# Second layer, from gB's blocks on: gate, branch and output products as three fp32r products of two parts in place of plain float32

## What was changed

In layer 2 the blocks of gB (8), of both branches (`ab`, 8) and of the output (8) are split into hi and lo. The lo parts take the place of the raw blocks; the hi parts go to places that have come free: columns of `hTb`, `wr_hi` and `wf_hi`. The splits of gB's and the branches' blocks stand in steps 10 to 17, a pair in each, those of the output blocks (`TAIL_SPLITS`) behind the last step. The high part of an even block is made on POOL and of an odd one on ACT (all on ACT for the output blocks), the low part of an even block on POOL and of an odd one on DVE. The gated rows `y1` and the merged rows are split too (ACT hi, DVE lo). The products of gB, the branches and the output row are `mm3`; the first four output blocks are done as one product of 512 columns, the other four as two of 256. The loads of the first four output blocks move from the end of step 12's list to the head of step 11's.

```diff
...
 
+PARTED = W[1, "gB", 0]
+PARTED_AT = {PARTED + 2 * i: 10 + i for i in range(8)}
+TAIL_SPLITS = range(OUT1, OUT1 + 8)
+
 def whole(n):
 
-    return n >= NW and BLOCKS[1][n - NW][0] not in ("vA", "kA", "kB", "vB")
-
-
-for n in range(BEFORE1, LATE1):
+    return NW <= n < PARTED and BLOCKS[1][n - NW][0] not in ("vA", "kA", "kB", "vB")
+
+for n in range(BEFORE1, OUT1):
     if whole(n):
+        continue
+    if n >= PARTED:
+        SPLIT_AT[1].setdefault(PARTED_AT[n - n % 2], []).append(n)
         continue
...
     LOAD_AT[1].setdefault(max(release_step(n), -1), []).append(n)
-LOAD_AT[1][12] += range(OUT1, OUT1 + 4)
+LOAD_AT[1][11] = [*range(OUT1, OUT1 + 4), *LOAD_AT[1][11]]
 BIAS_BUFS = 2
...
         yg = [[at("yg_hi", [P, KC, NB], F32R, 136), at("yg_lo", [P, KC, NB], F32R, 156)],
-              None]
+              [at("y1_hi", [P, KC, P], F32R, 148), at("y1_lo", [P, KC, P], F32R, 188)]]
         mg = [[at("mg0_hi", [P, KC, NB], F32R, 40), at("mg0_lo", [P, KC, NB], F32R, 88)],
-              at("mg1", [P, KC, P], F32, 144)]
+              [at("mg1_hi", [P, KC, P], F32R, 144), at("mg1_lo", [P, KC, P], F32R, 88)]]
         gate = [at(f"gate{i}", [P, NB], F32, 188 + 2.5 * i) for i in range(2)]
         merged = [at("merged0", [P, NB], F32, 193), at("merged1", [P, NB], F32, 60)]
-        y1, z_row, merged_row = [h_f[0][:, :, i * P:i * P + P] for i in (0, 1, 3)]
-        gate_row = [h_f[1][:, :, i * P:i * P + P] for i in (1, 2)]
+        y1, z_row = [h_f[0][:, :, i * P:i * P + P] for i in (0, 1)]
+        merged_row = z_row
+        gate_row = [h_f[1][:, :, i * P:i * P + P] for i in (2, 3)]
         g_row = at("g_row", [P, D], F32, 60)
...
         def hi_engine(n):
-            return "act" if n <= 1 or n in IN_A or n in OUT0_LATE or (n >= BEFORE1 and n % 2) else "pool"
+            return "act" if n <= 1 or n in IN_A or n in OUT0_LATE or (n >= BEFORE1 and n % 2) or n >= OUT1 else "pool"
 
...
                        *(n for n in range(LATE0, BEFORE1) if not whole(n))] + [n for s in sorted(SPLIT_AT[1]) for n in SPLIT_AT[1][s]]
+        SPLIT_ORDER += TAIL_SPLITS
         NTH = {n: i for i, n in enumerate(SPLIT_ORDER)}
...
 
+        def hi_place(n):
+
+            i, j = divmod(n - PARTED, 2)
+            if 8 <= i < 10:
+                return lambda first, count: wf_hi[:, n - OUT1 + first:n - OUT1 + first + count]
+            r = (2, 3, 0, 1)[i % 4] if i < 8 else i - 8
+            if r < 2:
+                return lambda first, count: wr_hi[:, 2 * r + j + first:2 * r + j + first + count]
+            at_ = (2, 0)[r - 2] + j
+            return lambda first, count: hTb[r - 2][:, :, (at_ + first) * P:(at_ + first + count) * P].rearrange(
+                "p k (b c) -> p b k c", b=count)
+
+        def hi_free(eng, n):
+
+            if n < PARTED:
+                return
+            i = (n - PARTED) // 2
+            if i < 2:
+                eng.wait_ge(pj_done, KV1 + 1)
+            elif i < 4:
+                eng.wait_ge(qk_done, OF_LAYER[1][FIRST_B[1]].g)
+            elif i < 8:
+                eng.wait_ge(*used(n - 8))
+            elif i < 10:
+                eng.wait_ge(av_done, END[1])
+            else:
+                eng.wait_ge(*used(n - 12))
+
+        def lo_place(n):
+
+            s = slot(n)
+            return w_lo[:, s:] if s < SLOTS else (wx_lo, None, wy_lo)[s // 4 - SLOTS // 4][:, s % 4:]
+
         def w_side(n, count, k):
...
             s = slot(n)
+            if n >= PARTED:
+                return hi_place(n)(0, count)[:, :, k, :], lo_place(n)[:, 0:count, k, :]
             if s < SLOTS:
...
         def o_psum(l, f):
-            return acc[:, ((0, 1, 6, 7, 5, 4, 6, 7, 5, 4), (6, 7, 0, 1))[l][f], :]
+            if l == 1:
+                return (acc[:, 6, 0:256], acc[:, 6, 256:512], acc[:, 7, 0:256], acc[:, 0, 0:256])[f]
+            return acc[:, (0, 1, 6, 7, 5, 4, 6, 7, 5, 4)[f], :]
 
...
             steps(1)
+            for n in TAIL_SPLITS:
+                split(n)
 
...
             pe.wait_ge(y_done, END[1])
-            pe.wait_ge(g2_out, len(G2))
 
...
                 if c >= 2:
-                    pe.wait_ge(mg_h, KC + c - 1)
+                    pe.wait_ge(mg_l, KC + c - 1)
                 for i in range(2):
...
 
-            def out_row(f, chunks):
-                n = OUT1 + 2 * O_UNITS[1][f][0]
+            def out_row(first, blocks, ps, chunks):
+                n = OUT1 + first
                 if chunks[0] == 0:
-                    pe.wait_ge(*landed(n))
-                    pe.wait_ge(*landed(n + 1))
-                    if f >= 2:
-                        pe.wait_ge(mm_done, 3 * (KC + 4))
+                    for i in range(blocks):
+                        pe.wait_ge(*split_done(n + i))
                 for k in chunks:
-                    pe.wait_ge(mg_h, KC + k // 2 + 1)
-                    mm = pe.matmul(o_psum(1, f)[:, 0:256], mg[1][:, k, :], whole_pair(n, k), start=k == 0, stop=k == KC - 1)
+                    if first == 0:
+                        pe.wait_ge(mg_l, KC + k // 2 + 1)
+                    mm = mm3(ps[:, 0:P * blocks], [v[:, k, :] for v in mg[1]], w_side(n, blocks, k), k == 0, k == KC - 1)
                 return mm
...
                 n = LATE1 + 2 * c
-                pe.wait_ge(*landed(n))
-                pe.wait_ge(*landed(n + 1))
-                pe.wait_ge(zy_done, 2 * HP + 4 * br + 4)
+                pe.wait_ge(*split_done(n))
+                pe.wait_ge(*split_done(n + 1))
+                if (c, br) == (1, 1):
+                    pe.wait_ge(g2_out, len(G2))
+                pe.wait_ge(yg_l, 2 * HP + 4 * br + 4)
                 if c >= 2:
                     pe.wait_ge(mm_done, 3 * (KC + c - 2) + br + 1)
-                for k in range(4):
-                    mm = pe.matmul(branch_psum(c, br), y1[:, 4 * br + k, :], whole_pair(n, 4 * br + k), start=k == 0, stop=k == 3)
+                for k in range(4 * br, 4 * br + 4):
+                    mm = mm3(branch_psum(c, br), [v[:, k, :] for v in yg[1]], w_side(n, 2, k), k == 4 * br, k == 4 * br + 3)
                 mm.then_inc(yo_done, 1)
...
             merge_transposes(2)
-            out_row(0, range(4))
+            out_row(0, 4, acc[:, 6, :], range(4))
             merge_transposes(3)
-            out_row(0, range(4, KC)).then_inc(o_done, 1)
-            for f in range(1, 4):
-                out_row(f, range(KC)).then_inc(o_done, 1)
+            out_row(0, 4, acc[:, 6, :], range(4, KC)).then_inc(o_done, 1)
+            out_row(4, 2, acc[:, 7, :], range(KC)).then_inc(o_done, 1)
+            pe.wait_ge(mm_done, 3 * (KC + 4))
+            out_row(6, 2, acc[:, 0, :], range(KC)).then_inc(o_done, 1)
 
...
                             staged_hi(n)
-                    for n in SPLIT_AT[l].get(s, ()):
-                        split_hi(n)
                     if l == 0:
+                        for n in SPLIT_AT[l].get(s, ()):
+                            split_hi(n)
                         for b in GATED_AT.get(s, ()):
...
                             gated_hi(b)
+                    else:
+                        for b in GATED1_AT.get(s, ()):
+                            gated_row_hi(b)
+                        for n in SPLIT_AT[l].get(s, ()):
+                            split_hi(n)
 
...
 
+            def merged_lo(c):
+                cols = slice(2 * c, 2 * c + 2)
+                dve.wait_ge(mg_h, KC + c + 1)
+                dve.scalar_tensor_tensor(out=mg[1][1][:, cols, :], in0=merge_psum(c).rearrange("p (k s) -> p k s", k=2), scalar=0.5,
+                                         in1=mg[1][0][:, cols, :].bitcast(F32), op0=ALU.mult, op1=ALU.subtract).then_inc(mg_l, 1)
+
+            for n in TAIL_SPLITS[:4]:
+                split_lo(n)
             dve.wait_ge(g2_out, len(G2))
...
                 cols = slice(2 * c, 2 * c + 2)
+                if c == 3:
+                    merged_lo(0)
+                elif c:
+                    split_lo(TAIL_SPLITS[2 * c + 3])
                 for br in range(2):
...
                                   ALU.add).then_inc(mm_done, 1)
+            for c in range(1, 4):
+                merged_lo(c)
             t = QT[1][0]
             for c in range(4):
-                dve.wait_ge(o_done, len(O_UNITS[0]) + c + 1)
+                dve.wait_ge(o_done, len(O_UNITS[0]) + max(c, 1))
                 xv = x_tile(1, t)[:, 256 * c:256 * c + 256]
...
             inverse_root(ROOT1 + 5)
 
...
```

More of the change, by code:

```diff
@@ L339 @@
         GATE_AT[l].setdefault(max(z + 1, last_of_pair(l, "AB"[b // HP], b % HP).i + LAG_Y), []).append(b)
+GATED1_AT = {s + 1: some for s, some in GATE_AT[1].items()}
 GATED_AT = {len(OF_LAYER[0]): (0,), len(OF_LAYER[0]) + 1: (1,), len(OF_LAYER[0]) + 2: (2,), len(OF_LAYER[0]) + 3: (3,)}
@@ L370, in build @@
         wx_raw = at("wx_raw", [P, 4, KC, P], F32, 156)
+        wy_lo = at("wy_lo", [P, 4, KC, P], F32R, 64)
+        wx_lo = at("wx_lo", [P, 4, KC, P], F32R, 156)
+        wr_hi = at("wr_hi", [P, 4, KC, P], F32R, 40)
```

(18 more changed lines are left out.)

## What the kernel has to compute

```python
def reference(x, positions, norm_g, w_in, rel_bias, sinks, w_a_out, w_b_out, w_out, final_g):
    for l in range(DEPTH):                       # DEPTH 2, SEQ 1024, D_MODEL 1024, float32
        h = rmsnorm(x, norm_g[l])
        proj = jnp.einsum('bsd,de->bse', h, w_in[l])
        qa, ka, va, za, qb, kb, vb, zb, ga, gb = jnp.split(proj, split_idx, axis=-1)
        ya = chunked_relbias_attention(...)      # 8 heads of 64, chunks of 64, 8 chunks back, clipped bias
        ya = jnp.einsum('bse,ed->bsd', ya * jax.nn.silu(za), w_a_out[l])
        ...
        yb = sliding_window_sink_gqa(...)        # 8 query heads, 2 key heads, 1 chunk back, a sink logit
        yb = jnp.einsum('bse,ed->bsd', yb * jax.nn.silu(zb), w_b_out[l])
        merged = jax.nn.sigmoid(ga) * ya + jax.nn.sigmoid(gb) * yb
        x = x + jnp.einsum('bsd,de->bse', merged, w_out[l])
    return rmsnorm(x, final_g)
```

## The kernel as it stood

| | |
|---|---|
| time, median of 3 runs | 753.23 us (751.38 to 766.91) |
| the profiled execution | 752.14 us, span 750.2 us |
| spans of the cores | 746.9 to 750.2 us |
| granted TensorE clock of the cores | 0.997 to 0.999 |
| PE busy | 726.6 us (97% of the span) |
| DVE busy | 387.8 us (52%) |
| POOL busy | 356.0 us (47%) |
| ACT busy | 283.0 us (38%) |
| chain that ended last | PE 80%, DVE 11%, ACT 3%, DMA 2%, issue 2% |

### One profiled run, no edit

One profiled execution on the slowest core, in us unless ns is written; L12 is line 12 of the kernel. 1 busy time (PEld: TensorE's weight loads), 2 busy tenths in 40 slices (PEclk: granted clock), 3 DMA queues, 4 the chain that ended last, 5 costly groups with the idle time before them and its releaser, 6 DMA issues.

```text
span 750.2 us, 12425 instructions; the slowest of 8 cores (746.9 to 750.2 us)
## 1 busy us (share of the span) xinstructions
PE 726.6 (97%) x4794; PEld 690.8 (92%) x4794; DVE 387.8 (52%) x935; ACT 283.0 (38%) x679; POOL 356.0 (47%) x311
## 2 busy tenths in 40 slices
PE   8899999999999989999999999999999999999996
PEld 6898999999999889999999999999888899978885
DVE  5874776666788896776511111112156235573422
ACT  5624675655655455454110111011313223443302
POOL 2215876665776356869545441661681016331000
PEclk9999999999999999999999999999999999999999
DMA  8323314311212132122232220323733035597770
GB/s 239 130 80 121 134 49 112 115 35 38 83 20 81 67 114 57 57 57 63 79 85 60 82 85 3 139 85 102 236 113 129 19 103 202 161 313 218 247 247 29
DMA packets 26076, 82.32 MB, mean 110 GB/s; under 512 B 3969, under 2 KB 4737, under 8 KB 26018
## 3 DMA queue, kind: packets, MB, share of 16 engines
q1 hardware_dynamic: 26018, 81.52, 34.4%
HBM read 79.76 MB, written 5.82 MB: 114 GB/s over the span
## 4 chain that ended last, share of the span: by engine, by line
PE 80%; DVE 11%; ACT 3%; DMA 2%; issue 2%; SPq 1%; DVEq 0%; ACTq 0%
PE acc L893 20%; PE acc L895 19%; PE acc L894 19%; PE acc L938 6%; DMA xt<-x 2%; PE acc L1018 2%; PE acc L1005 2%; PE acc L1197 2%; PE acc L1186 2%; DVE pt L1637 1%; PE acc L980 1%; PE acc L981 1%; DVE rc L1585 1%; PE acc L993 1%; DVE xt L1506 1%
## 5 line engine op out<-in xcount | busy, mean ns | idle before, releaser
L893 PE MATMUL acc<-hTb,w_hi 128*128 128x320 f32 x576 | 178.9, 311 | 1.0 <-DVE k L1534 1.0
L895 PE MATMUL acc<-hTb,w_lo 128*128 128x320 f32 x576 | 178.0, 309 | 0.0
L894 PE MATMUL acc<-hTb,w_hi 128*128 128x320 f32 x576 | 178.0, 309 | 0.0
L794 POOL TENSOR_TENSOR w_lo<-w_raw,w_hi 128x1024 fp32r<-128x1024 f32 x60 | 148.4, 2474 | 16.1 <-ACT w_hi L1229 11.8
L788 POOL TENSOR_SCALAR w_hi<-w_raw 128x1024 fp32r<-128x1024 f32 x52 | 57.0, 1096 | 146.6 <-DMA w_raw<-weights 130.3
L893 PEld LDWEIGHTS acc<-hTb,w_hi 128*128 128x128 f32 x576 | 108.2, 188 | 1.3 <-issue 1.3
L894 PEld LDWEIGHTS acc<-hTb,w_hi 128*128 128x128 f32 x576 | 108.2, 188 | 0.0
L895 PEld LDWEIGHTS acc<-hTb,w_lo 128*128 128x128 f32 x576 | 108.1, 188 | 0.0
L893 PE MATMUL acc<-w_hi,hTb 128*128 128x256 f32 (+1 forms) x248 | 76.0, 306 | 0.4 <-DVE qb L1552 0.3
L826 POOL TENSOR_TENSOR bm<-bias,pad_f 128x640 f32<-128x640 f32 (+1 forms) x48 | 75.2, 1568 | 0.9
L842 POOL TENSOR_SCALAR s<-s,small 128x640 f32<-128x640 f32 (+1 forms) x48 | 37.6, 782 | 79.5 <-DVE small L1625 79.2
(11 more groups left out here) (218 smaller groups left out, 1561.1 us busy)
## 6 DMA issues: line engine op xcount, KB each, us to landing
w_raw<-weights SPq DMA_DIRECT2D x94, 512.0 KB, 4.5
wy_raw<-weights SPq DMA_DIRECT2D x12, 512.0 KB, 6.9
bias<-bias_dram SPq DMA_DIRECT2D x16, 320.0 KB, 3.9
xt<-x SPq DMA_DIRECT2D x8, 512.0 KB, 11.8
wo_raw<-weights SPq DMA_DIRECT2D x6, 512.0 KB, 8.2
bias_dram<-ext_dram SPq DMA_DIRECT2D x1, 2560.0 KB
xr<-x SPq DMA_DIRECT2D x5, 512.0 KB, 10.4
wx_raw<-weights SPq DMA_DIRECT2D x4, 512.0 KB, 10.7
```

The lines of the kernel that those rows point to most:

```text
L794: pool.tensor_tensor(lo, raw, hi.bitcast(F32), ALU.subtract).then_inc(lo_pool, 1)
L893: pe.matmul(dst, stat[0], mov[0], start=first, stop=False)
L894: pe.matmul(dst, stat[0], mov[1], start=False, stop=False)
L895: return pe.matmul(dst, stat[1], mov[0], start=False, stop=last)
```

## A guess before measuring

TensorE was taken to bound the kernel: 753.2 us before, less 7 for cheaper products, plus 2.5 for new waits and 0.5 for the merged row's low part, gave about 749 us, range 744.5 to 753.5.

## Measured

Change in run time: +2.5%.

The changed kernel takes 770.74 us (770.29 to 771.74), the kernel before 752.31 us; the ratio is 1.0253 (95% interval 1.0238 to 1.0267). It is slower by 18.4 us, where about 4 us less was forecast (749 us from 753.2 us).

The account below looks back on a forecast made before the run.

Parts of the forecast that it names:

- TensorE bounds the kernel here and runs without a gap: From gB's pieces to the last output product TensorE runs nearly without a gap; the final norm hangs on its last product.
- 96 depth steps get cheaper by 0.08 us, 7 us in all: In gB, branches and output, three fp32r instructions (0.36 us) replace two float32 ones (0.44 us): 7.7 us, taken as 7.
- GpSimd needs 38 us, mostly where it was idle, and ends at about 731 us: GpSimd's high parts (1.10 us) and low parts (2.47 us) from about 686 us, the last just ahead of their use.
- New waits of 2 to 3 us before the first output row: Some splits held by late loads, ScalarE and VectorE taking parts in program order ahead of merging: 2.5 us in the sum.
- Half a microsecond for the merged row's low part: The merged row's own low part, before the output products, adds 0.5 us.
- The strongest way to the other side: At merging pairs 2 and 3, late output blocks hold VectorE, TensorE idles 8 to 10 us: 755 us; no own chance given.

## Looking back

### Why the prediction was wrong

The main cause of the 18.4 us: VectorE is held up by GpSimd. VectorE's low parts and gated-row parts subtract one SBUF tensor from another, and GpSimd's split operations, which read SBUF, hold them up for as long as one of them runs; since VectorE works in program order, the attention sums and the merge that TensorE needs come late. New waits of TensorE (20.0 us) and the lower clock behind them (5.7 us), less the 7.2 us that the products gained, make up the difference. When GpSimd filled the same places for about as long (2.65 us each, against 2.4 to 3.5 us) by writing only, the kernel took 753.5 and 754.3 us in place of 770.7 us, and VectorE's 128x1024 parts took 1.2 us (one 2.06 us) in place of up to 3.4 us. With VectorE's low parts cut to an eighth and GpSimd's whole it took 758.4 us, more than with GpSimd's cut to an eighth and VectorE's whole (753.0 to 754.7 us). The Trainium skill states this rule in "SBUF — State Buffer", section "Who interferes with whom": two SBUF inputs on VectorE contend with a GpSimd instruction that reads SBUF, not with one that only writes it. The runs agree in both halves: 0.28 us became up to 2.5 us beside GpSimd's reads and stayed 0.28 to 0.29 us beside its writes.

- *TensorE bounds the kernel here and runs without a gap.* Right for the kernel before: one wait of 0.74 us behind 697 us.
- *96 depth steps get cheaper by 0.08 us, 7 us in all.* Right: 7.2 us by the starts of the instructions. Every kernel with the new products has this gain.
- *GpSimd needs 38 us, mostly where it was idle, and ends at about 731 us.* GpSimd was priced by itself (and 686 + 38 is 724, so 7 us of the 731 were not accounted for). Its low parts took 2.4 to 3.5 us, the last ended at 739.0 us; but its lateness is not what cost: with GpSimd busy until 735.4 us by writing alone the 17 us were gone.
- *New waits of 2 to 3 us before the first output row.* This is the step that failed. They were 20 us; 12 us of them came even before the merge, 10.7 us of these in three waits on attention sums and a gated row, and 8.4 us at the merge. Two things were missing. VectorE's parts were named but not priced, neither alone (1.22 us) nor beside GpSimd (up to 3.4 us). And nothing was said of VectorE's own chain for TensorE, which was a few operations of 0.3 to 0.9 us a step and now stood behind them. The kernel before already showed the spread on this very operation. Its four low parts on VectorE took 1218/1840/2579 ns (minimum, median, maximum), and the one at 634.73 us ran beside a GpSimd operation that reads two SBUF tensors (its line, then one row each of the timelines of DVE and POOL in the kernel before):

```profile
L1519 DVE TENSOR_TENSOR w_lo<-w_raw,w_hi x4: 1218/1840/2579, 12.7 to 634.7; 128x1024 fp32r<-128x1024 f32 x4
634.73 2.46 DVE L1519 TENSOR_TENSOR w_lo<-w_raw,w_hi 128x1024 fp32r<-128x1024 f32 x1
634.53 1.57 POOL L826 TENSOR_TENSOR bm<-bias,pad_f 128x640 f32<-128x640 f32 x1
```

- *Half a microsecond for the merged row's low part.* The trace shows nothing of it: none of TensorE's waits of 0.2 us or more lies there, and it was busy for 11.65 of the 12 us from 750 us on, the stretch of the output row.
- *TensorE's clock.* Not in the sum. The waits let it fall: 61 instructions at 0.21 us in place of 0.12 us, 5.7 us. It comes with the waits: the three kernels with 5 to 7 us of waits (GpSimd only writing, its low parts an eighth, both engines' an eighth) have 17 to 21 of them.
- *The strongest way to the other side: output blocks land late and VectorE stands on their low parts ahead of the merge, 755 us.* The direction was right, and so was a wait of 8 to 10 us there (8.38 us), but by luck: VectorE worked without idling for 11.2 us, ahead of the first merge, on four parts whose data lay ready, three of them held up by GpSimd; it waited for no block. The other 12 us of waits and the clock were not in it.

What the change could give is also less than its 7 us. With both engines' low parts cut to an eighth the kernel took 751.0 to 753.2 us, no measurable gain over before (ratio 1.0021, 0.998 to 1.0062): ScalarE's high parts and the order in which VectorE takes tail parts ahead of the merge still make TensorE wait for 4.8 us, and the clock takes 1.8 us. That this order is the reason is read from that trace; it was not tried by itself. With GpSimd left out of the split and all computed (24 low parts on VectorE in place of 12, 24 high parts on ScalarE in place of 16) it took 763.6 to 765.6 us, 6 us less than the change: the amount of splitting costs as well, but less than GpSimd's reads beside it.

### What to carry to other kernels

Before giving idle time of GpSimd work that reads SBUF, look at what VectorE does beside it: price its operations with two SBUF inputs at up to the length of GpSimd's operation on top of their own (0.28 us became up to 2.5 us, 1.22 us up to 3.4 us), and follow what stands behind them in program order. A group's minimum and maximum, not its mean, show such a meeting in the profile of the kernel before. And when TensorE has no slack, a wait can cost more than itself, as the clock can fall with it: here 20 us of new waits brought 5.7 us more.

### What the runs showed of the hardware

A VectorE operation with one input in PSUM is not held up: in the changed kernel the attention's sums, one input in PSUM and one in SBUF, took 0.86 and 0.89 us for two at 704.51 and 710.11 us with GpSimd at work; in the kernel before they took 0.86 and 0.89 us with GpSimd idle.

TensorE's granted clock fell from full (2.4 GHz) to half (1.2 GHz) after short waits too. Stretches of the changed kernel, core 6 (us, busy time with the count of PE, PEld, DVE, ACT and POOL, granted clock, DMA share, GB/s):

```profile
705.50:711.40 5.90, 5.88 (x27) 5.90 (x28) 4.07 (x5) 1.63 (x3) 5.74 (x3) 0.50 0.68 258
711.40:718.00 6.60, 3.59 (x30) 3.42 (x29) 5.42 (x6) 2.48 (x5) 6.43 (x5) 0.98 0.64 221
741.80:745.70 3.90, 3.89 (x18) 3.90 (x19) 3.83 (x7) 0.00 (x0) 0.00 (x0) 0.50 0.01 2
750.00:762.00 12.00, 11.65 (x76) 10.40 (x74) 3.20 (x9) 3.95 (x11) 0.00 (x0) 1.00 0.00 0
```

The first follows a wait of 4.51 us, the third one of 8.38 us. In the kernel with both engines' low parts an eighth as long, a wait of 2.57 us was followed by it too: from 723.59 us the instructions started 0.21 us apart until 726.9 us. A wait of 3.15 us (until 730.32 us, changed kernel) was not, and no run here says why. GpSimd's memset of 128x1024 took 0.95 us, its subtraction of the same size 2.4 us.
